# Ordering the attention groups of a layer by kind instead of by head pair

## The diff under test

The list of units has all four swa groups of a layer first and then its four fox groups, where before the kinds alternated pair by pair. The tile of the attention output that a group writes and the groups whose units the refills of the fox buffers wait for are adapted to the new numbering. Units, their contents, and the order of the refills stay.

```diff
     for l in range(DEPTH):
-        for pr in range(NPAIR):
-            for kind in ("swa", "fox"):
+        for kind in ("swa", "fox"):
+            for pr in range(NPAIR):
                 for s in range(2):
                     units.append(dict(l=l, kind=kind, pr=pr, what="sample", ...
...
         def pair_tile(g):
 
-            return g % NG // 2 + (0 if g % 2 else NPAIR)
+            return (g + NPAIR) % NG
...
                 for pr in range(NPAIR):
-                    prev = last_sample_of_g[max(l * NG + 2 * pr - 1, 0)]
+                    prev = last_sample_of_g[l * NG + NPAIR + pr - 1]
                     if pr:
                         sp.wait_ge(scores_ready, prev + 1)
                         sp.dma_start(kc[:, :], ck_fox[l, pr]).then_inc(kc_loaded, 16)
...
                     if pr:
                         sp.wait_ge(av_done, prev + 1)
                         sp.dma_start(vc[:, :], cv_fox[l, pr]).then_inc(vc_loaded, 16)
-                        sp.wait_ge(nf_added, UNITS[last_of_g[l * NG + 2 * pr - 1]]["ki"] + 1)
+                        sp.wait_ge(nf_added, UNITS[last_of_g[l * NG + NPAIR + pr - 1]]["ki"] + 1)
                     sp.dma_start(nf_pmt[:, :], nf_rows[l, 2 * pr:2 * pr + 2, :].rearrange("(o h) t -> o (h t)", o=1)
                                  .to_broadcast([P, 2 * TP])).then_inc(nfp_loaded, 16)
```

## What the kernel has to compute

```python
for l in range(DEPTH):
    a = _rmsnorm(h_p, g_attn[l])
    q_a, k_a, v_a, logf, q_b, k_b, v_b = _project(a, w_in[l], ...)
    F = jnp.cumsum(logf, axis=1)
    y_a = _fox_attention(q_a, k_a, v_a, F, F, pos_p, pos_p)     # 8 heads, forget bias F_q - F_k
    y_b = _swa_prompt(q_b, k_b, v_b, sink_l, slopes)            # 8 heads, 2 kv heads, window, ALiBi, sinks
    h_p = _merge(h_p, y_a, y_b, w_out[l])                       # concat -> one output projection -> residual
    h_p = _channel(h_p, l, ...)                                 # SwiGLU or top-2-of-8 experts
    ...
    # the same for 8 sample sequences of 16 tokens, whose keys and values are
    # cache_fox_* (256 past tokens) or cache_swa_* (128) followed by the new ones
```

## Where the time went without the edit

| | |
|---|---|
| time, median of 3 runs | 1334.44 us (1332.75 to 1334.71) |
| profiled execution: its own time, its span | 1334.44 us, 1332.5 us |
| TensorE (PE) busy | 1214.4 us, 91% of the span |
| VectorE (DVE) busy | 817.1 us, 61% |
| ScalarE (ACT) busy | 643.4 us, 48% |
| GpSimd (POOL) busy | 210.5 us, 16% |
| chain that ended last | PE 79%, ACT 7%, DVE 7%, issue 4%, DMA 2%, POOL 1% |

### Profiler output for the unedited kernel

The page is one execution under the profiler, slowest core; times in us unless marked ns, Lnnn a source line. Parts: engine busy times, 40 slices in busy tenths (PEclk is TensorE's granted clock), DMA queues, the critical chain, the costliest instruction groups (busy, mean ns, idle before and its releaser), DMA issues.

```text
span 1332.5 us, 20549 instructions
## 1 busy us (share of the span) xinstructions
PE 1214.4 (91%) x7480; PEld 1087.1 (82%) x7480; DVE 817.1 (61%) x1195; ACT 643.4 (48%) x1051; POOL 210.5 (16%) x243
## 2 busy tenths in 40 slices
PE   4998988996999998996998898987999999999992
PEld 2997544596999998995996555887999999999992
DVE  3389556335444443335288656355888888898893
ACT  3343355333222322222343545335878878878870
POOL 2111343222000000113111334220011001001000
PEclk8999599598999998997999879977999999999996
DMA  5361233022343343331361223265999999999973
GB/s 185 114 237 66 78 114 132 1 95 70 120 127 113 124 142 117 110 122 50 109 213 60 105 85 131 77 227 178 351 388 360 357 387 354 366 387 364 354 283 152
DMA packets 57327, 246.71 MB, mean 185 GB/s; under 512 B 7168, under 2 KB 10832, under 8 KB 54832
## 3 DMA queue, kind: packets, MB, share of 16 engines
q1 hardware_dynamic: 52768, 232.78, 48.5%
q0 software_dynamic: 4064, 11.52, 2.3%
q10 hardware_dynamic: 432, 1.57, 0.3%
HBM read 235.22 MB, written 11.68 MB: 185 GB/s over the span
## 4 chain that ended last, share of the span: by engine, by line
PE 79%; ACT 7%; DVE 7%; issue 4%; DMA 2%; POOL 1%; SPq 0%; ACTq 0%; POOLq 0%; DVEq 0%
PE bank L685 21%; PE bank L687 21%; PE bank L686 21%; PE bank L789 3%; ACT WH L444 2%; PE bank L768 2%; PE bank L736 2%; PE bank L756 1%; DVE WL L450 1%; PE bank L843 1%; ACT prob L1122 1%; PE bank L804 1%; PE bank L752 1%; PE bank L798 1%; DVE rs L1336 1%
## 5 line engine op out<-in xcount | busy, mean ns | idle before, releaser
L450 DVE TENSOR_TENSOR WL<-raw,WH 128x1024 fp32r<-128x1024 f32 (+3 forms) x206 | 298.6, 1453 | 207.6 <-ACT WH L444 206.1
L444 ACT ACTIVATE WH<-raw 128x1024 fp32r<-128x1024 f32 (+3 forms) x206 | 255.2, 1242 | 332.7 <-PE bank L687 332.6
L685 PE MATMUL bank<-aH,WH 128*128 128x400 f32 (+1 forms) x688 | 245.5, 357 | 9.9 <-POOL aL L577 6.8
L686 PE MATMUL bank<-aL,WH 128*128 128x400 f32 (+1 forms) x688 | 238.4, 347 | 0.0
L687 PE MATMUL bank<-aH,WL 128*128 128x400 f32 (+1 forms) x688 | 238.3, 346 | 0.0
L685 PE MATMUL bank<-WH,xTH 128*128 128x352 f32 x512 | 169.5, 331 | 3.8 <-DVE WL L450 1.9
L450 DVE TENSOR_TENSOR WL<-raw_more,WH 128x1408 fp32r<-128x1408 f32 (+1 forms) x96 | 155.1, 1623 | 23.8 <-ACT WH L444 23.0
L687 PE MATMUL bank<-WH,xTL 128*128 128x352 f32 x512 | 165.7, 324 | 0.0
L686 PE MATMUL bank<-WL,xTH 128*128 128x352 f32 x512 | 165.3, 323 | 0.0
L444 ACT ACTIVATE WH<-raw_more 128x1408 fp32r<-128x1408 f32 (+1 forms) x96 | 131.9, 1382 | 33.3 <-PE bank L687 33.2
L685 PEld LDWEIGHTS bank<-aH,WH 128*128 128x128 f32 x688 | 130.1, 189 | 16.1 <-issue 6.8
(11 more groups left out here) (203 smaller groups left out, 1927.8 us busy)
## 6 DMA issues: line engine op xcount, KB each, us to landing
raw<-w_egu SPq DMA_DIRECT2D x64, 704.0 KB, 6.0
raw_more<-w_egu SPq DMA_DIRECT2D x64, 704.0 KB, 6.1
raw<-w_gu SPq DMA_DIRECT2D x44, 512.0 KB, 3.5
raw<-w_col SPq DMA_DIRECT2D x26, 512.0 KB, 3.9
raw<-w_ed SPq DMA_DIRECT2D x16, 768.0 KB, 6.9
raw_more<-w_ed SPq DMA_DIRECT2D x16, 768.0 KB, 6.2
raw<-w_d SPq DMA_DIRECT2D x16, 704.0 KB, 4.0
raw<-w_ed SPq DMA_DIRECT2D x16, 640.0 KB, 6.9
```

What stands on the lines that cost most here:

```text
L444: nc.scalar.activation(WH[:, p % SPL, 0:w], landing(p), ACT.Copy).then_inc(hi_ready, 1)
L450: nc.vector.tensor_tensor(WL[:, p % SPL, 0:w], landing(p), WH[:, p % SPL, 0:w].bitcast(F32), ALU.subtract).then_inc(lo_ready, 1)
L685: mm(out, aw[0], bw[0], start=start, stop=False)
L686: mm(out, aw[0], bw[1], start=False, stop=False)
```

## On the chip

New time over old: 1.032, so slower.

The change makes the kernel slower: 1381.1 us median (1367.31 to 1388.88) for 1334.44 us, a ratio of 1.032 with a 95% interval of 1.0267 to 1.0373. The profiled execution took 1376.74 us, 42.3 us more than that of before. Repeats of one kernel lie far apart here, with the granted clock low where the time is long (on the chip of most experiments the kernel before took 1333.85 to 1359.88 us at a mean clock of 0.931 to 0.902), so the ratios compare only undisturbed executions: here 16 of 20 of the kernel after (1367.31 to 1385.97 us), and for the experiments those of the kernel before on the same chip.

A forecast was written before the change was run, and what follows sets the result against it. The prediction took TensorE to set the pace in attention. Unchanged work counted zero, and late nf_pmt refills added 4 us to 1334.4 us, giving 1338 us, with 1327 to 1351 us in eight cases of ten.

The forecast's parts named there:

- Which buffer is tight: Fox-to-fox borders: kc's refill stays hidden; nf_pmt, requested only behind vc after a group's last unit, lands too late.
- How long VectorE waits: VectorE waits for nf_pmt some 1.3 us at three layer 0 borders, 3 us at three in layer 1; 13 us.
- What of it reaches TensorE: Attention: four units in flight absorb part of VectorE's 13 us of waits; 4 us counted as reaching TensorE.
- The clock: Way to a faster result: full clock in layer 0's last fox group and output projection, about 1326 us; faster 0.2.
- The one stretch that was foreseen as a gain: Last fox group of layer 0, at 0.50 granted before: some 3 us would come back at full clock.
- The sum that starts at zero: Whole kernel: only groups are reordered; matmuls, vector work and bytes stay, so the change begins at zero before refill waits.

## Afterwards

### Why the prediction was wrong

The main cause of the 3.2%: with the fox groups in a row, the single buffer nf_pmt, which holds a fox group's rows of cumulated forget logs, is refilled too late. VectorE waits for it at fox-to-fox borders, 16.1 us in four waits in the profiled execution, and within three of them, and 1.8 us behind the fourth, TensorE's granted clock falls from 1.0 to 0.5 (2.4 to 1.2 GHz) and stays there after the rows have come. With a second nf_pmt buffer, asked for earlier, as the only edit the changed kernel took 1349.05 us and was 0.7% above the kernel before on the same chip instead of 3.2%; with the old order and nf_pmt asked for late the kernel took 1370.69 us, 2.4% above it. How a wait brings the clock down is not shown: at the three borders of layer 1 it fell before TensorE had run out of work, and without late rows it also fell at some borders (5 of 17 fox groups behind the first of a layer that were at full clock, against 11 of 11 with late rows).

- **Which buffer is tight: right.** The prediction took the refill of the past keys (kc) as hidden and nf_pmt as the one that comes late at fox-to-fox borders. In attention of the kernel after, VectorE, ScalarE and TensorE wait for no transfer but that of nf_pmt. The 17 us that the prediction gives a fox group are the length of a window that reaches into the next group; the fox group in it took 14.2 us.
- **How long VectorE waits: nearly right.** Some 13 us were foreseen, 1.3 us at each of three borders in layer 0 and 3 us at each of three in layer 1. Measured: one wait of 2.48 us in layer 0, and 5.13, 4.24 and 4.27 us in layer 1. The longest transfer took 7.14 us instead of 5.8, between the megabytes of vc and kc.
- **What of it reaches TensorE: wrong, and this is the step that failed.** "Four units are in flight, so part of that 13 us is absorbed; I count 4 us as reaching TensorE" treats a wait as something that costs at most its own length. The fox groups lost 31.9 us, twice the waits, where 4 us were counted. In layer 0 a single wait of 2.48 us went with 15.0 us of loss: the group took 19.3 us, the next 22.1, at half clock and with no further wait on nf_pmt. In the old order with late rows, 19.7 us of waits made attention 36.9 us longer.
- **The clock: seen on the wrong side.** The prediction named half-clocked stretches only as something that the new order might win back (1326 us). At half clock a group is bound by TensorE, busy 22.2 of 22.2 us in the third fox group of layer 0, so it pays in full there, 18 to 22 us for about 14. The one stretch that was foreseen as a gain was priced too low as well: the last fox group of layer 0 took 30.7 us at 0.51 before and 21.1 us at 0.99 in the profile of two buffers with an early fox group, 9.6 us and not 3.
- **The sum that starts at zero: wrong by the swa groups.** Matmuls and bytes stayed, but attention of layer 0 begins at half clock in both orders. Before, the clock came back at the end of the first fox group, after some 29 us. With four swa groups first it came back only at the end of the fox group behind them, 83 us in, and the swa groups took 66.0 us for 52.5. That is 13.5 us, and the swa groups of layer 1 gave back 3.0. This rest is what remains with two buffers (143.4 us for 130.6 in layer 0).

The Trainium skill, "TensorE: Matmul & The Clock Gate", section "HAM oscillation — how this bites in real kernels", describes a kernel whose transfers leave TensorE waiting between bursts, so that it re-enters each burst at half rate. The trace of the kernel after agrees in the outcome, a granted 1.00 ahead of all four waits and 0.50 behind. It does not agree in the order at the three borders of layer 1, where the clock fell 0.8 to 2.8 us before the wait of 1.5 to 2.1 us that the late rows made for TensorE. The Trainium skill says on the same page, in the section "What's actually happening", that activity releases the throttle. Here the measurement decides for the kernel at hand: TensorE was busy 65.19 of 66 us in the swa groups of layer 0 at a granted 0.50 throughout, while in layer 1 a row of such groups held 1.00 in 12.2 us each.

Is a row of one kind worse in itself? Not in layer 1: with two buffers its attention takes 112.9 us by kind and 112.0 us alternating, and most fox groups in a row held full clock in 13 to 15 us (one fell to 0.70 and took 17.6). What stays open is the rest in layer 0. Filling part of TensorE's wait ahead of attention with matmuls did not keep the clock (the change with them took 1386.41 us); the second buffer together with these matmuls took 1370.44 us. With the second buffer and the first fox group of layer 0 moved up behind the first swa group (1348.23 us), that fox group did not bring the clock back in the execution that was profiled. In the traces of six of the kernels (the one with both the buffer and the matmuls left out), none of the 14 swa groups of layer 0 behind the first that began at half clock got it back, and the first fox group did in four of six. So four swa groups first put off the return, but what brings it back was not found, and one execution of each kernel does not tell how often it comes.

### What to carry to other kernels

Before work on a single-buffered operand is put back to back, look in the trace for when its request can be issued at the earliest and set that plus its landing time, with its neighbours in the queue, against the first reader. Where TensorE paces a stage of small matmuls, price a new wait by the clock behind it as well: compare the same group at granted 1.0 and 0.5 (14 and 19 to 22 us here) and ask how far the trace shows a low stretch to last. A second buffer for the one late operand (272 KB per refill) took away most of the loss; it would have been the companion of this change. A request for the single buffer ahead of that for the past values (vc), which held it up by 3.4 us at one border, was not tried.

### What the runs showed of the hardware

- The clock can stay down long after a wait: in the old order one of 3 us was followed by a swa group at 0.50 throughout (19.9 us for 13.7) and a fox group of 21.4, which had a wait of 3.24 us of its own. In layer 1 of the kernel after it came back about 14 us after each of its three falls.
- The same work can end either way: with the same matmuls and the same gap of 0.73 us, the clock held at one fox-to-fox border of layer 1 with two buffers and fell at the next.
- It stayed at 0.50 for all of the 66 us of swa groups in layer 0, with TensorE busy 65.19 us.
- Extra matmuls can go with a longer time: with 14 of them, 2.80 us inside a wait, it was 1370.44 us for 1349.05 us in the kernel with two buffers (ratios to the kernel before 1.0214 and 1.0074, intervals apart). With one buffer no difference is clear (1.0354 and 1.032). No cause is shown for either.
